# Gates of three row blocks computed between the first FFN and the last stage, rows transposed by DMA

**Profiler page.** The page is one execution under the profiler, slowest core; times in us unless marked ns, Lnnn a source line. Parts: engine busy times, 40 slices in busy tenths (PEclk is TensorE's granted clock), DMA queues, the critical chain, the costliest instruction groups (busy, mean ns, idle before and its releaser), DMA issues.

```text
span 2904.0 us, 45166 instructions; the slowest of 8 cores (2865.0 to 2904.0 us)
## 1 busy us (share of the span) xinstructions
PE 2383.4 (82%) x13976; PEld 1187.5 (41%) x13976; DVE 1193.6 (41%) x2394; ACT 891.0 (31%) x2186; POOL 400.5 (14%) x823
## 2 busy tenths in 40 slices
PE   4998896989989899888899464567886987897996
PEld 2454343444444444444454132333433443444453
DVE  2343242543544644543542124342425344444442
ACT  1121122342433533533543251321302131224210
POOL 1010111111101111132441111110001001000100
PEclk9999898999999999999999776788888999898998
DMA  9899977446455444276785725455584326143432
GB/s 176 146 182 210 244 180 205 149 121 197 146 150 168 143 144 162 94 176 148 150 177 166 185 70 122 121 150 159 145 206 148 137 98 215 62 180 100 165 133 87
DMA packets 102995, 444.13 MB, mean 153 GB/s; under 512 B 20624, under 2 KB 33552, under 8 KB 67696
## 3 DMA queue, kind: packets, MB, share of 16 engines
q1 hardware_dynamic: 64448, 303.44, 30.8%
q0 software_dynamic: 38320, 137.81, 25.6%
HBM read 456.14 MB, written 94.97 MB: 190 GB/s over the span
## 4 chain that ended last, share of the span: by engine, by line
PE 61%; DMA 14%; DVE 7%; issue 7%; ACT 6%; POOL 2%; SPq 1%; DVEq 0%; ACTq 0%; POOLq 0%
PE ps L1218 23%; PE ps L1238 15%; PE ps L1254 4%; PE ps L2286 4%; PE ps L2332 3%; DMA arena<-wscr 3%; DVE arena L1560 2%; DMA arena<-w_gu 2%; DMA wscr<-arena 2%; DMA o_kv<-arena 2%; ACT arena L1516 2%; DMA arena<-w_d 2%; PE ps L1353 1%; PE ps L1204 1%; PE ps L1335 1%
## 5 line engine op out<-in xcount | busy, mean ns | idle before, releaser
L1218 PE MATMUL ps<-arena 128*128 128x512 bf16 x4224 | 979.6, 390 | 19.9 <-DMA arena<-w_gu 11.1
L1218 PEld LDWEIGHTS ps<-arena 128*128 128x128 bf16 x4224 | 416.3, 100 | 511.0 <-issue 73.0
L1238 PE MATMUL ps<-arena 128*128 128x512 bf16 x2200 | 498.3, 386 | 10.2 <-DMA arena<-w_d 10.0
L1574 DVE SCALAR_TENSOR_TENSOR arena<-arena,ps 128x512 f32<-128x512 f32 x264 | 181.5, 687 | 565.2 <-ACT arena L1430 565.2
L1238 PEld LDWEIGHTS ps<-arena 128*128 128x128 bf16 x2200 | 216.0, 100 | 268.3 <-issue 29.9
L1430 ACT ACTIVATE arena<-ps 128x512 f32<-128x512 f32 x264 | 158.1, 599 | 462.5 <-PE ps L1218 462.4
L1560 DVE SCALAR_TENSOR_TENSOR arena<-arena 128x1024 bf16<-128x1024 f32 (+1 forms) x136 | 174.0, 1281 | 204.6 <-POOL arena L1746 204.2
L1516 ACT ACTIVATE arena<-ps,arena 128x256 bf16<-128x256 f32 x384 | 176.8, 473 | 264.1 <-DVE arena L1665 263.9
L1580 DVE TENSOR_TENSOR arena<-ps,arena 128x512 bf16<-128x512 f32 x264 | 182.3, 690 | 69.0 <-PE ps L1218 60.4
L1417 ACT ACTIVATE arena<-arena 128x1024 bf16<-128x1024 f32 x136 | 143.3, 1056 | 217.4 <-DVE arena L2510 59.2
L1204 PE MATMUL ps<-arena 128*128 128x128 bf16 x952 | 83.0, 238 | 154.2 <-DVE arena L1560 154.1
(11 more groups left out here) (206 smaller groups left out, 2288.1 us busy)
## 6 DMA issues: line engine op xcount, KB each, us to landing
arena<-wscr SPq DMA_DIRECT2D x171, 1024.0 KB, 5.9
wscr<-arena SPq DMA_DIRECT2D x42, 1024.0 KB, 10.9
arena<-w_gu POOLq DMA_DIRECT2D x33, 1024.0 KB, 10.9
arena<-wscr SPq DMA_DIRECT2D x18, 768.0 KB, 4.9
arena<-w_d POOLq DMA_DIRECT2D x12, 1024.0 KB, 12.1
arena<-xo SPq DMA_DIRECT2D x17, 512.0 KB, 12.4
hs<-arena POOLq DMA_DIRECT2D x17, 512.0 KB, 7.8
arena<-hs SPq DMA_DIRECT2D x17, 512.0 KB, 6.8
```

The costliest lines, as they stand in the source:

```text
L1218: ins = e.matmul(self.ps[f.i][:, 0:512], lhsT=wv[:, w, k, col], rhs=self.uT1[:, k, 0:512], start=(k == 0), stop=(k == 7))
L1238: ins = e.matmul(self.ps[f.i][:, :], lhsT=self.hT[:, s.f0 + k, x * 128:(x + 1) * 128], rhs=wv[:, k, :], start=(s.part == 0 and k == 0), st ...
L1574: e.scalar_tensor_tensor(out=t[:, 0:512], in0=t[:, 0:512], scalar=1.0, in1=self.ps[g.i][:, :], op0=ALU.add, op1=ALU.mult).then_inc(self.fr ...
```

**Starting point.**

| what | value |
|---|---|
| time, median of 3 runs (lowest to highest) | 2900.96 us (2900.74 to 2907.54) |
| the profiled execution: its time, and the span of its slowest core | 2905.5 us, 2904.0 us |
| spans of the 8 cores | 2865.0 to 2904.0 us |
| TensorE busy | 2383.4 us, 82% |
| VectorE busy | 1193.6 us, 41% |
| ScalarE busy | 891.0 us, 31% |
| GpSimd busy | 400.5 us, 14% |

**Computes.**

```python
u = rmsnorm(x, norm_g)
h = x + 0.5 * ((silu(u @ w_gate) * (u @ w_up)) @ w_down)             # first FFN
z = rmsnorm(h, mix_norm) @ w_in                                      # q, k, v of A and B, then two gates
q_a, k_a, v_a, q_b, k_b, v_b, g_a, g_b = split(z)
# A: sliding window; B: three dilated groups (1, 4, 16), mixed by their softmax denominators
h = h + (sigmoid(g_a) * (o_a @ w_branch_a) + sigmoid(g_b) * (o_b @ w_branch_b)) @ w_out
h = h + cross_attn(rmsnorm(h, mem_q_norm), memory keys, memory values)
h = h + 0.5 * SwiGLU_2(rmsnorm(h, ffn2_norm))
y = rmsnorm(h, final_norm)
```

**Modification.** The gates of own blocks 1 to 3 leave the chains in the last stage. Their rows are read back and normed once ahead (`plan_ahead`, `plan_pg`), the gate matmuls (`plan_gh`) stand between the dilation-16 units and within block 0's chain, the sigmoids go to DRAM (`pool_gs`) and come back by a load before each chain (`sp_gl`). Every normed tile of 128 rows is turned by eight DMA transposes that ScalarE issues, in place of the eight transposes on TensorE and their copy out of PSUM. The memory's keys and values are computed in the first stage, stored, and loaded before the last. An attention unit's transposes follow its scores by two steps instead of one, with three P buffers; the FFN's temporary buffers go from three to two to make room. The order of a chain is shifted by a step in places, weights are kept in DRAM at a later point for all but the first FFN, and the cast of keys and values goes from GpSimd to VectorE.

```diff
...
+        self.tmp = [c(2560, F32) for _ in range(2)]
+        P2 = c(2048)
         self.wslot = [c(8192) for _ in range(NW)]
         self.o_st = self.at
...
+        self.P = [c(2048) for _ in range(2)] + [P2]
...
         h = self.hT.rearrange("p f t -> p (f t)")
-        self.MU = h[:, 8192:10240].rearrange("p (k t) -> p k t", k=8)
+        self.at = self.o_Q
+        self.MU = c(4096).rearrange("p (k t) -> p k t", k=8)
+        self.mkb = [c(1024) for _ in range(2)]
+        self.MKT0 = c(2048).rearrange("p (h t) -> p h t", h=4)
+        self.MV0 = c(2048).rearrange("p (x f) -> p x f", x=2)
+        assert self.at <= self.o_Q + 16384
+        self.SG = [h[:, j * 1024:j * 1024 + 512] for j in range(8)], [h[:, j * 1024 + 512:j * 1024 + 1024] for j in range(8)]
+        self.SGT = [h[:, 8192 + i * 1280:8192 + i * 1280 + 1280] for i in range(4)]
         self.at = self.o_oab
-        sa = [c(1280) for _ in range(2)]
+        g1 = c(2560)
         self.at = self.o_QS
-        sb = [c(1280) for _ in range(2)]
-        self.SG = [([h[:, j * 1024:j * 1024 + 512] for j in range(8)], [h[:, j * 1024 + 512:j * 1024 + 1024] for j in range(8)]), (sa, sb)]
...
-        n.old = self.norms[n.i - 2].tr if n.i >= 2 else None
+        n.old = self.norms[n.i - 2] if n.i >= 2 and self.norms[n.i - 2].uT is not None else None
...
-        n.tr = self.pl.take()
-        n.ev = "act" if n.i % 2 else "dve"
+        n.tr = 128 * self.pl.nth(("ut", n.i % 2))
+        n.war = self.uT_read.get(id(n.uT))
         self.step("nc").n = n
...
+        s.old = self.gus[s.n - 2].last if s.n >= 2 else None
         self.gus.append(s)
         b.gu.append(s)
+        self.uT_read[id(self.uT1)] = s.last
...
-        u.P_old = self.seq[u.n - 2].T if u.n >= 2 else None
+        u.P_old = self.seq[u.n - 3].T if u.n >= 3 else None
...
     def attn(self):
 
-        t, v = self.at_T, self.at_V
+        v, t = self.at_V, self.at_T[0]
         if v:
             self.plan_V(v)
-        self.at_V = t
-        self.at_T = None
-        if self.queue:
-            u = self.queue.pop(0)
+        u = self.queue.pop(0) if self.queue else None
+        if u:
             self.plan_S(u)
-            self.at_T = u
         if t:
             self.plan_T(t)
+        self.at_V, self.at_T = t, [self.at_T[1], u]
 
     def attn_open(self):
-        return len(self.queue) + (self.at_T is not None) + (self.at_V is not None)
+        return len(self.queue) + sum(u is not None for u in self.at_T + [self.at_V])
...
+    def plan_memory(self):
+
+        self.memn = []
+        for x in range(2):
+            t = Rec()
+            t.src, t.row = self.xm, 128 * x
+            t.slot, t.after = self.xfree.pop(0)
+            t.nload = self.pl.nth(("x", t.slot))
+            self.step("ld").t = t
+            n = self.new_norm(t, GMEMKV, self.MU, 128 * x, [(self.s_x[t.slot], 16 * t.nload)])
+            self.plan_na(n)
+            self.plan_nb(n)
+            self.xfree.append((t.slot, [(self.s_u, n.i + 1)]))
+            self.memn.append(n)
+        for n in self.memn:
+            self.plan_nc(n)
+        self.plan_gain(1, GMIX, [(self.s_u, self.memn[1].i + 1)])
...
+        self.plan_memory()
...
+            if i == 1:
+                for x in range(4):
+                    self.plan_mk("mk" if x < 2 else "mv", x % 2)
             if nxt:
...
         b.TB = 128 * len(b.idx)
-        b.uTg = self.uT1 if c == 0 else self.uTm
+        b.uTg = self.uT1
...
+    def plan_ahead(self, b, uT, xs):
+
+        b.uTp, b.ghs, b.parts = uT, [], [(j, w) for j in range(8) for w in range(3 if b.TB > 512 else 2)]
+        b.pg = []
+        for x in xs:
+            t = Rec()
+            t.src, t.row = self.hs, b.idx[x] * 128
+            t.slot, free = self.xfree.pop(0)
+            t.nload = self.pl.nth(("x", t.slot))
+            t.after = free + [self.own[b.idx[x]].saved]
+            self.step("ld").t = t
+            b.pg.append(self.new_norm(t, GMIX, uT, 128 * x, [(self.s_x[t.slot], 16 * t.nload)]))
+
+    def plan_pg(self, b, x):
+        n = b.pg[x]
+        self.plan_na(n)
+        self.plan_nb(n)
+        self.xfree.append((n.t.slot, [(self.s_u, n.i + 1)]))
+
+    def plan_gh(self, b, count=1):
+
+        for _ in range(count):
+            s = self.step("gh")
+            s.b, (s.j, s.w) = b, b.parts.pop(0)
+            if s.j % 2 == 0 and s.w == 0:
+                b.gjob = self.pl.job("gate", s.j // 2, 4096)
+            s.job = b.gjob
+            s.f = self.pl.take()
+            self.uT_read[id(b.uTp)] = s.f
+            if s.w == 0:
+                b.ghs.append([])
+                s.n = self.nsg
+                self.nsg += 1
+            else:
+                s.n = b.ghs[-1][0].n
+            b.ghs[-1].append(s)
+            if not b.parts or b.parts[0][0] != s.j:
+                if s.j % 2:
+                    s.job.done = (self.full[s.f.i], s.f.k)
+                self.step("gs").h = b.ghs[-1]
+                b.stored = self.nsg
+
+    def plan_gl(self, b, parts):
+        s = self.step("gl")
+        s.b, s.parts = b, parts
...
         first = b.c == 0
-        if f == 2 and not first:
+        if f == 4 and not first:
             self.plan_load3(b)
+        if f == -4 and not first:
+            self.plan_gl(b, (0, 1, 2))
...
                 self.plan_br(b, j)
                 self.plan_br(b, j + 1)
-            if f == 6 + j // 2 and not first:
-                self.plan_ga(b, j)
-                self.plan_ga(b, j + 1)
-        if f == 11:
+                if b.c == 3 and j == 0:
+                    self.plan_gl(b, (3, 4))
+        if f == 12:
             if b.c == 3:
                 for s in range(4):
                     self.plan_cl(s)
-            for half in range(2):
-                self.plan_rows(b, half, "out", 8)
+            self.plan_rows(b, 0, "out", 8)
+        if f == 13:
+            self.plan_rows(b, 1, "out", 8)
             b.rout = b.tiles[-1].down[1]
             if b.c == 3:
                 for s in range(8):
                     self.plan_cl(s, True)
         for x in range(nt):
-            if f == 12 + x // 2:
+            if f == 13 + x // 2:
...
                 self.plan_nc(b.nq[x])
-        if f == 15:
+        if f == 16:
             for j in range(4):
                 self.plan_mq(b, j)
-        for x in range(11 if b.c == 3 else 7):
-            if f == 16 + x // 2:
+        for x in range(12 if b.c == 3 else 8):
+            if f == min(21, 17 + x // 2):
                 self.plan_cross(b, x)
...
+        self.plan_ahead(c1, self.uTm, range(4))
+        for x in range(2):
+            self.plan_pg(c1, x)
         self.plan_qkv(last)
         self.step("sst")
         self.plan_v16(0)
         self.plan_v16(1)
+        for x in range(2):
+            self.plan_nc(c1.pg[x])
+            self.plan_pg(c1, x + 2)
         self.plan_ga(c0, 4)
-        mem = []
+        self.step("mkl")
+        self.plan_ga(c0, 5)
         for x in range(2):
-            t = Rec()
-            t.src, t.row = self.xm, 128 * x
-            t.slot, free = self.xfree.pop(0)
-            t.nload = self.pl.nth(("x", t.slot))
-            t.after = free
-            self.step("ld").t = t
-            n = self.new_norm(t, GMEMKV, self.MU, 128 * x, [(self.s_x[t.slot], 16 * t.nload)])
-            self.plan_na(n)
-            self.plan_nb(n)
-            self.xfree.append((t.slot, [(self.s_u, n.i + 1)]))
-            mem.append(n)
-        self.memn = mem
-        self.plan_ga(c0, 5)
-        for n in mem:
-            self.plan_nc(n)
-        self.plan_gain(0, GFFN2, [(self.s_u, mem[1].i + 1)])
+            self.plan_nc(c1.pg[x + 2])
+        self.plan_ahead(c3, self.uT1, range(5))
+        self.plan_gain(0, GFFN2, [(self.s_u, self.blocks[-1].n1[-1].i + 1)])
         for r in range(16):
             self.unit("16", r=r)
         k = 0
         while self.attn_open():
             self.attn()
             k += 1
-            if k in (6, 10):
+            if k in (7, 11):
                 self.plan_v16(k // 4 + 1)
-            if k in (2, 4):
-                self.plan_ga(c0, 5 + k // 2)
-            if k in (7, 9):
-                self.plan_mk("mk", (k - 7) // 2)
-            if k in (11, 13):
-                self.plan_mk("mv", (k - 11) // 2)
+            if k <= 2:
+                self.plan_ga(c0, 5 + k)
+            elif c1.parts:
+                self.plan_gh(c1)
+            if k in (4, 6, 8, 10, 12):
+                self.plan_pg(c3, k // 2 - 2)
         self.last16 = len(self.seq) - 1
         self.step("sc")
+        for n in c3.pg:
+            self.plan_nc(n)
+        self.plan_ahead(c2, self.uTm, range(4))
         for f in range(-4, 22):
             self.chain_at(c0, f)
+            if f in (-2, -1):
+                self.plan_pg(c2, f + 2)
+            if f in (-1, 0):
+                self.plan_gh(c3, 3)
+            if f == 0:
+                for x in range(2, 4):
+                    self.plan_pg(c2, x)
+                for n in c2.pg:
```

(191 more changed lines are left out.)

90 lines of the change are left out of this document (50 added, 40 removed).

**Estimate beforehand.** TensorE was taken to bound the last stage, and a chain of waits through softmax, norms and loads the stretch ahead. Terms -75 - 75 - 25 + 60 + 10 = -105 us gave about 2795 us, range 2700 to 2920 us.

**After the run.** The edit cost 29.1% of the run time.

The changed kernel took 3753.13 us (median of 4 runs, lowest 3743.84) against 2904.01 us; the ratio is 1.291, with a 95% interval of 1.287 to 1.296. The profiled execution took 3746.28 us.

What follows compares the result with a forecast made beforehand.

Steps and rivals of the forecast that it cites:

- Gates out of the last stage and the memory out of the hole: Last stage and the stretch from 1620 to 1860 us: 75 us credited for moved gates, 25 us for the memory's projections.
- The price of an issue: ScalarE's queue: 0.5 to 0.8 us per transpose issue, 4 to 6 us per tile, 480 to 760 us in all.
- What the issue costs TensorE: While ScalarE issues, tanh and exponentials wait, then TensorE: 0.5 us per tile, 60 us; transfers' latency perhaps 10 us.
- The credit for the transposes: TensorE's transposes of normed tiles and its idle time just before them: 40 us of work and 35 us of waits saved.
- The way to the other side: ScalarE as new limit: 2.5 us per tile, 300 us against 175 saved, near 3025 us; chance of slower 0.19.

**Why the prediction was wrong.**

The forecast was 2795 us, 105 us faster, and the kernel became 849 us slower. The main cause: each of 119 normed tiles is turned by eight DMA transposes whose issue takes 1.265 us each, one after the other in ScalarE's in-order queue, 1204 us in all at the median. With these transposes put back on TensorE and all else of the change kept, the kernel took 2812 us; with the DMA transposes alone put into the kernel before, it took 3751.5 us. So the DMA transposes cost about 940 us, and the rest of the change gained about 85 us.

- **Gates out of the last stage and the memory out of the hole: right in sum.** The hole is the stretch between the first and the last stage, where TensorE stood idle for 106 of 240 us. The forecast credited 75 us for the gates and 25 us for the memory's projections. With the transposes on TensorE the rest of the change made the profiled span 84 us shorter (2904.0 to 2819.6 us): the last stage lost 145 us, the stretch ahead of the first gate matmul grew by 26 us and the one from there to the second FFN by 34 us. TensorE's busy time in the hole rose from 134 to 172 of 240 us, at a higher granted clock (0.79 to 0.91 in place of 0.63 to 0.72). What each of the two parts is worth was not separated.
- **The price of an issue: mis-sized by a factor of about two.** The forecast took 0.5 to 0.8 us from SyncE's issue of a plain load; a transpose's issue took 1.265 us, 10.2 us for a tile in place of 4 to 6.
- **What the issue costs TensorE: the step that failed.** The forecast let TensorE lose 0.5 us for each tile, 60 us in all, as if the queue's time could be hidden behind matmuls, and 10 us more for the transfers' latency; it had no row for either. The changed kernel's span was 925 us longer than with the transposes on TensorE, 7.8 us for each of 119 tiles. In the first stage alone it was 495 us.
- **Two ways by which it costs.** First, while ScalarE issues, its other work stands in its queue: copies out of PSUM, tanh, softmax exponentials, the norms' squares. At the start TensorE ran 63 matmuls and then idled 20.4 us for a tanh that stood behind 48.3 us of issues. By the traces 336 us of TensorE's idle time ended with work of ScalarE, against 55 us with the transposes on TensorE and 79 us with the issues moved to SyncE. With them on SyncE, where ScalarE is free, the kernel took 3308 us: 440 us of the loss gone, some 495 us left. Second, the rows are turned late whoever issues: TensorE idled 484 us for landings with ScalarE issuing and still 424 us with SyncE, where on TensorE the transposes waited 90 us for a norm. These late rows are most of the 495 us; waits for loads grew by 123 us beside them, and how much of that comes from SyncE's queue stays open.
- **How far the first way goes by itself: not fully separated.** With the transposes on TensorE and unused DMA transposes on ScalarE's queue beside them, 4 for each tile added some 220 to 250 us and 8 added 805 to 822 us. Waits for the spare tiles are in both, and in both every second tile's copy out of PSUM stands behind the issues. So both hold more than the issue alone, and neither can simply be added to the 495 us: 8 issues and those would make more than the whole loss.
- **The credit for the transposes: not seen.** The forecast gave 75 us for 83.0 us of TensorE's transposes and 154.2 us of idle time ahead of them. That work left TensorE, but the other matmuls took longer at a lower granted clock (0.833 in the mean, 0.918 before), so its busy time did not fall (2383 to 2388 us), and 154 us of waits for a norm became 484 us of waits for landings. Eight transposes on TensorE with the clock at full speed take 0.61 us in the trace of the kernel with them put back; eight issues take 10.2 us.
- **The way to the other side was named, but too cheaply.** It put TensorE's loss at 2.5 us for each tile and the time at 3025 us; the loss by all ways together came to three times that.

The Trainium skill's page "VectorE: DVE Perf Modes", section "The three transpose paths", gives 390 ns for a 128x128 bf16 transpose on TensorE and 1309 ns by DMA. The trace's issue of 1265 ns lies close to the second figure, but the landing came 3.2 us after the start of the issue (median); on TensorE one took 238 ns on average in the kernel before, less than the first figure, and here the measurements decide. The Trainium skill's page "VectorE: DVE Perf Modes", section "Rules for kernel authors", advises TensorE for a 128x128 transpose where the result may go to PSUM. The runs agree: 2812 us on TensorE, 3744 us by DMA.

**What to carry to other kernels.**

Count the issues of a DMA before its bytes, and price them in the queue that issues them: here one issue took about 1.2 us at both sizes tried, and an engine whose copies free PSUM could not spare eight in a row. Price the lateness too: rows that are turned by eight issues in a row come some 10 us after their norm, from either queue tried. A share of busy time doesn't show such a cost, for ScalarE's fell from 31% to 23% while its queue became the head of the chain. Where one change has several parts, time each by itself: here one gained about 3% and the other lost 29%, and the sum hid the gain.

**What was new about the hardware.**

- A DMA transpose's issue took a median of 1.265 us on ScalarE's queue and 1.233 us on SyncE's, with least values of 1.1 us; with 64 rows in place of 128 it stayed at 1.20 against 1.21 us.
- Some issues took far longer where the DMA engines were busy: the 16 issues from 77.8 us on took 48.3 us, with a DMA share of 0.98 in that stretch. Their median was still 1.33 us; four of them took 3.9 to 10.7 us. In another busy stretch (2900 to 3000 us, DMA share 0.95) the longest of 32 took 2.3 us, so why those four were slow stays open.
- A transpose of 128x128 landed a median of 3.2 us after the start of its issue, 38.6 us at most.
